# Between layer 0's experts and the convolution: the order of value product, turned tiles, weight splits and small loads is changed

### What does this kernel compute?

```python
def mixer_cd(x, hist_c, hist_d, w_in, conv_c_w, conv_c_b, ln_c_g, ln_c_b, conv_d_w, w_out):
    h = jnp.einsum('ntd,de->nte', x, w_in)
    glu = h[..., :D_C] * jax.nn.sigmoid(h[..., D_C:2 * D_C])
    cc, new_hist_c = causal_dwconv(glu, hist_c, conv_c_w)
...
for l in range(DEPTH):
...
    kp = mem_project(mem_prompt, w_k[l])
    vp = mem_project(mem_prompt, w_v[l])
...
    hp = layer_norm(DN_ALPHA * hp + hier_moe(hp, *moe_w), ln_g[l, 2], ln_b[l, 2])
    hs = layer_norm(DN_ALPHA * hs + hier_moe(hs, *moe_w), ln_g[l, 2], ln_b[l, 2])
```

### What was edited?

TensorE takes the value parts 0 and 1, turns tiles 0 and 1, then part 2, tiles 2 and 3, the first half of part 3 (memory rows 0 to 127), the last tile, and the second half of part 3; group 0 of the gate product is made whole, behind the history transposes. The keys and values get two row buffers each; GpSimd's queue stores the keys behind the last fetch of expert rows, and ScalarE's queue the values. The small rows are loaded to another place in the arena, ahead of the copies of the keys. Gate weights 0 and 1 are split between the turned tiles, and 2 and 3 behind them (their low halves behind the history copies). The waits that protect the buffers move accordingly.

```diff
--- before.py
+++ after.py
@@ -356,7 +356,7 @@
         mem_rows = area(0, 2048, "p (m n) -> p m n", m=MT)
         kv_rows = [area(4074 + 1024 * i, 1024) for i in range(2)]
         memT = area(0, 2048, "p (k n) -> p k n", k=KC)
-        kv2_rows = [area(4352 + 1024 * i, 1024) for i in range(2)]
+        kv2_rows = [area(at + 1024 * i, 1024) for at in (4352, 7680) for i in range(2)]
 
         ZW, SW = HIST + SEQ, HIST + TS
         ZL = ZW + NB * SW
@@ -376,9 +376,9 @@
         CL = CW + NB * CSW
         gluT = area(0, G4 * CL, "p (g n) -> p g n", g=G4)
         acc = area(3256, G4 * TOK, "p (g n) -> p g n", g=G4)
-        c_rows = area(3256, 1024, "p (j n) -> p j n", 4 * HC, j=2)
-        d_rows = area(4280, 512, p=NB * HDD)
-        tap_rows = area(4792, 512, p=CROWS)
+        c_rows = area(2048, 1024, "p (j n) -> p j n", 4 * HC, j=2)
+        d_rows = area(3072, 512, p=NB * HDD)
+        tap_rows = area(3584, 512, p=CROWS)
         DW, DSW = HDD + SEQ, HDD + TS
         DL = DW + NB * DSW
         cxT = area(5432, G4 * DL, "p (g n) -> p g n", g=G4)
@@ -605,10 +605,9 @@
                     if wait_kv:
 
                         if key[1]:
-                            sp.wait_ge(sig("tails_stored"), 16 * (1 + NB + 2 * MT))
-                        else:
-                            for par in range(2):
-                                sp.wait_ge(sig(f"kv_stored{par}"), 16 * MT)
+                            sp.wait_ge(sig("tails_stored"), 16 * (1 + NB + MT))
+                        for par in range(2):
+                            sp.wait_ge(sig(f"kv_stored{par}"), 16 * (MT + key[1]))
                     wait_release(sp, i_raw)
                     for dst, part in src(raw[i_raw % RING][:, :]):
                         sp.dma_start(dst, part).then_inc(sig(f"raw_landed{i_raw % RING}"), 16)
@@ -1327,11 +1326,11 @@
                 pe.transpose(ps[0:1, 0, 0:1], ident[0:1, 0:1], ident[0:1, 0:1]).then_inc(sig("plain_used"), 1)
                 pe.wait_ge(sig("mem2_hi"), past("mem2_hi") + MT)
 
-                def memory_part(name, q):
+                def memory_part(name, q, parts=range(MT)):
 
                     i = RAW[(name, q)]
                     pe.wait_ge(sig(f"raw_landed{i % RING}"), LANDED[i])
-                    for m in range(MT):
+                    for m in parts:
                         if name == "wv1" and q == 0:
                             pe.wait_ge(sig("kv_copied"), 2 * MT + m + 1)
                         for kk in range(2):
@@ -1341,21 +1340,24 @@
                                                start=(q == 0 and kk == 0), stop=(q == 3 and kk == 1))
                         if q == 3 and m == 0:
                             mm.then_inc(sig("kv2_mm"), 1)
-                    mm.then_inc(sig("plain_used"), 1)
+                    if MT - 1 in parts:
+                        mm.then_inc(sig("plain_used"), 1)
+
+                def turned(t):
+                    to_columns(f"moe{l}", t, rows(t), h[:, t, :], lambda: pe.wait_ge(sig(f"moe{l}_row"), past(f"moe{l}_row") + t + 1))
 
                 for q in range(4):
                     memory_part("wk1", q)
                 memory_part("wv1", 0)
-                for t in range(TILES):
-                    if t < 3:
-                        memory_part("wv1", t + 1)
-                    if t == LASTT - 1:
-                        pe.wait_ge(sig("kv_copied"), 4 * MT)
-                    if t == LASTT:
-                        pe.wait_ge(sig(f"moe{l}_hi"), past(f"moe{l}_hi") + 3)
-                        pe.wait_ge(sig(f"moe{l}_lo"), past(f"moe{l}_lo") + 3)
-                        half_columns("glu", "wglu", 0)
-                    to_columns(f"moe{l}", t, rows(t), h[:, t, :], lambda: pe.wait_ge(sig(f"moe{l}_row"), past(f"moe{l}_row") + t + 1))
+                memory_part("wv1", 1)
+                turned(0)
+                turned(1)
+                memory_part("wv1", 2)
+                turned(2)
+                turned(3)
+                memory_part("wv1", 3, (0,))
+                turned(4)
+                memory_part("wv1", 3, (1,))
 
             def conv_layer():
 
@@ -1370,7 +1372,9 @@
                         mm = pe.transpose(ps[:, 6 + j, g * P:g * P + 4 * HC], c_rows[:, j, g * P:(g + 1) * P], ident[0:4 * HC, 0:4 * HC])
                 mm.then_inc(sig("hist1_tr"), 1)
                 pe.wait_ge(sig("moe0_hi"), past("moe0_hi") + TILES)
-                half_columns("glu", "wglu", 1)
+                column_product("glu", "wglu", 0, 0, 0)
+                pe.wait_ge(sig("kv_copied"), 4 * MT)
+                column_product("glu", "wglu", 0, 1, 1)
 
                 for g in range(1, G4):
                     if g == 1:
@@ -1603,7 +1607,7 @@
 
             def attention(l):
 
-                act.wait_ge(sig("tails_stored"), 16 * (1 + NB + l * (2 * MT + 3 + NB)))
+                act.wait_ge(sig("tails_stored"), 16 * (1 + NB + l * (MT + 3 + NB)))
                 for u in range(4):
                     if u == 3:
                         key_copy(l, 0)
@@ -1742,7 +1746,6 @@
 
                 for par in range(2):
                     act.wait_ge(sig(f"y{par}_stored"), 16 * EXPERTS // 2)
-                act.wait_ge(sig("moe0_combined"), past("moe0_combined") + TILES)
                 small = sig("small_landed1")
                 act.dma_start(c_rows, a["state_conv_c"][0].rearrange("(j b) i n -> (b i) j n", j=2)).then_inc(small, 16)
                 act.dma_start(d_rows, a["state_conv_d"][0].rearrange("b i n -> (b i) n")).then_inc(small, 16)
@@ -1822,33 +1825,33 @@
                     act.wait_ge(sig("mem2_tr"), past("mem2_tr") + m + 1)
                     act.activation(memT[:, :, m * P:(m + 1) * P], pair_chunks(C_ + m), ACT.Copy).then_inc(sig("mem2_hi"), 1)
 
-                def memory_rows(w, name, out):
-
-                    for m in range(MT):
-                        n = 2 * MT + MT * w + m
-                        if m == 0:
-                            act.wait_ge(sig("kv2_mm"), past("kv2_mm") + w + 1)
-                        else:
-                            act.wait_ge(sig("plain_used"), PLAIN[(name, 3)] + 1)
-                        if w:
-                            act.wait_ge(sig("tails_stored"), 16 * (1 + NB + MT))
-                        elif m == 0:
-                            for par in range(2):
-                                act.wait_ge(sig(f"y{par}_stored"), 16 * EXPERTS // 2)
-                        act.activation(kv2_rows[m], pair_flat(m), ACT.Copy).then_inc(sig("kv_copied"), 1)
-                        act.wait_ge(sig("kv_copied"), n + 1)
-                        act.dma_start(out[1, 0, m * P:(m + 1) * P].rearrange("m h c -> m (h c)"), kv2_rows[m]).then_inc(sig("tails_stored"), 16)
-
-                memory_rows(0, "wk1", o_memk)
-                for t in range(TILES):
-                    if t == 3:
-                        memory_rows(1, "wv1", o_memv)
-                        for g in range(G4):
-                            make_hi(("wglu", g))
-                    if t == LASTT:
-                        act.wait_ge(sig("tails_stored"), 16 * (1 + NB + 2 * MT))
-                        conv_small()
-                    columns_hi(f"moe{l}", t, rows(t))
+                def memory_rows(w, name, m):
+
+                    n = MT * w + m
+                    if m == 0:
+                        act.wait_ge(sig("kv2_mm"), past("kv2_mm") + w + 1)
+                    else:
+                        act.wait_ge(sig("plain_used"), PLAIN[(name, 3)] + 1)
+                    act.activation(kv2_rows[n], pair_flat(m), ACT.Copy).then_inc(sig("kv_copied"), 1)
+                    if w:
+                        act.wait_ge(sig("kv_copied"), 2 * MT + n + 1)
+                        act.dma_start(o_memv[1, 0, m * P:(m + 1) * P].rearrange("m h c -> m (h c)"), kv2_rows[n]).then_inc(sig("tails_stored"), 16)
+
+                conv_small()
+                memory_rows(0, "wk1", 0)
+                memory_rows(0, "wk1", 1)
+                columns_hi(f"moe{l}", 0, P)
+                columns_hi(f"moe{l}", 1, P)
+                make_hi(("wglu", 0))
+                columns_hi(f"moe{l}", 2, P)
+                columns_hi(f"moe{l}", 3, P)
+                make_hi(("wglu", 1))
+                act.wait_ge(sig(f"moe{l}_combined"), past(f"moe{l}_combined") + TILES)
+                memory_rows(1, "wv1", 0)
+                columns_hi(f"moe{l}", LASTT, NS)
+                memory_rows(1, "wv1", 1)
+                make_hi(("wglu", 2))
+                make_hi(("wglu", 3))
 
 
         @block.vector
@@ -2352,7 +2355,7 @@
                     if n < TILES:
                         normalise(tag, n, m, hv, summed, gb[0:m, 0, :], tag)
 
-            def combine(l, lo_keys):
+            def combine(l):
                 tag = f"moe{l}"
                 for t in range(TILES + 1):
                     if t < TILES:
@@ -2367,15 +2370,18 @@
                         m, hv = rows(t - 1), h[0:rows(t - 1), t - 1, :]
```

(27 more changed lines are left out.)

### Where does the old version spend its time?

One profiled execution on the slowest core, in us unless ns is written; L12 is line 12 of the kernel. 1 busy time (PEld: TensorE's weight loads), 2 busy tenths in 40 slices (PEclk: granted clock), 3 DMA queues, 4 the chain that ended last, 5 costly groups with the idle time before them and its releaser, 6 DMA issues.

```text
span 1588.8 us, 22177 instructions
## 1 busy us (share of the span) xinstructions
PE 1467.3 (92%) x8615; PEld 1200.9 (76%) x8615; DVE 1087.7 (68%) x1329; ACT 707.5 (45%) x649; POOL 216.3 (14%) x326
## 2 busy tenths in 40 slices
PE   6899999999799999998989987998897899999985
PEld 5787888867678888885489966797676688888862
DVE  3625661356599999993669996703556798999945
ACT  3433121432367777771132123214403577777730
POOL 1110120002211111112300012200012011111113
PEclk9999999999899999999989999999999899999998
DMA  9520084244479999995662101552616599999964
GB/s 335 203 111 1 32 266 186 80 186 168 168 269 404 384 387 377 375 350 213 214 198 81 54 1 42 178 195 80 265 64 244 197 379 382 373 363 377 371 257 170
DMA packets 107139, 356.76 MB, mean 225 GB/s; under 512 B 12537, under 2 KB 42265, under 8 KB 90145
## 3 DMA queue, kind: packets, MB, share of 16 engines
q1 hardware_dynamic: 87952, 312.89, 53.2%
q0 software_dynamic: 15552, 38.98, 6.5%
q10 hardware_dynamic: 3553, 3.73, 0.8%
HBM read 343.33 MB, written 28.72 MB: 234 GB/s over the span
## 4 chain that ended last, share of the span: by engine, by line
PE 74%; DVE 14%; DMA 3%; ACT 3%; issue 3%; POOL 1%; ACTq 1%; SPq 0%; POOLq 0%; DVEq 0%
PE ps L1196 33%; PE ps L729 13%; PE ps L760 8%; PE ps L1339 3%; DVE wlo L1862 2%; PE ps L1182 2%; PE ps L1025 2%; PE ps L1047 2%; DVE arena L2409 2%; PE ps L1000 2%; PE ps L779 2%; DVE gb L2409 2%; DVE xlo L1865 1%; DVE bn L1875 1%; DVE wlo L2098 1%
## 5 line engine op out<-in xcount | busy, mean ns | idle before, releaser
L2098 DVE TENSOR_TENSOR wlo<-raw,whi 128x2048 fp32r<-128x2048 f32 x128 | 289.9, 2286 | 25.6 <-ACT whi L1658 25.4
L1196 PE MATMUL ps<-whi,xhi 128*128 128x512 f32 x768 | 292.0, 407 | 13.5 <-issue 5.4
L1196 PE MATMUL ps<-wlo,xhi 128*128 128x512 f32 x768 | 284.4, 397 | 0.0
L1196 PE MATMUL ps<-whi,xlo 128*128 128x512 f32 x768 | 284.4, 397 | 0.0
L1658 ACT ACTIVATE whi<-raw 128x2048 fp32r<-128x2048 f32 x128 | 242.9, 1919 | 33.2 <-PE ps L1196 30.3
L1196 PEld LDWEIGHTS ps<-whi,xhi 128*128 128x128 f32 x768 | 144.3, 191 | 45.8 <-issue 8.5
L1196 PEld LDWEIGHTS ps<-wlo,xhi 128*128 128x128 f32 x768 | 146.5, 191 | 34.6
L1196 PEld LDWEIGHTS ps<-whi,xlo 128*128 128x128 f32 x768 | 146.7, 191 | 33.0
L2098 DVE TENSOR_TENSOR wlo<-arena,whi 128x2048 fp32r<-128x2048 f32 x64 | 146.4, 2287 | 23.1 <-ACT whi L1658 23.1
L1865 DVE TENSOR_TENSOR xlo<-ps,xhi 128x1024 fp32r<-128x1024 f32 (+2 forms) x108 | 107.3, 996 | 67.0 <-ACT xhi L1478 26.6
L1862 DVE TENSOR_TENSOR wlo<-raw,whi 128x2048 fp32r<-128x2048 f32 x48 | 108.5, 2286 | 64.8 <-ACT whi L1473 64.6
(11 more groups left out here) (345 smaller groups left out, 2212.4 us busy)
## 6 DMA issues: line engine op xcount, KB each, us to landing
raw<-in_w_up_dram SPq DMA_DIRECT2D x66, 1024.0 KB, 7.9
arena<-in_w_gate_dram SPq DMA_DIRECT2D x60, 1024.0 KB, 8.0
raw<-in_w_down_dram SPq DMA_DIRECT2D x60, 1024.0 KB, 7.5
raw<-in_w_k_dram SPq DMA_DIRECT2D x8, 1024.0 KB, 7.9
raw<-in_w_v_dram SPq DMA_DIRECT2D x8, 1024.0 KB, 10.7
raw<-in_w_q_dram SPq DMA_DIRECT2D x8, 1024.0 KB, 9.0
whi_rows<-in_cache_mem_k_dram SPq DMA_DIRECT2D x8, 1024.0 KB, 5.1
raw<-in_w_o_dram SPq DMA_DIRECT2D x8, 1024.0 KB, 7.3
```

The costliest lines, as they stand in the source:

```text
L1196: mm = pe.matmul(ps[:, bank + half, :], x[:, k, :], w[s][:, at:at + 512], start=(k == 0 and n == 0), stop=(k == 2 * k_unit - 1 and n == 2))
L2098: dve.tensor_tensor(wlo[s % RING][:, :], moe_raw[moe_slot(l, k)], whi[s % RING][:, :].bitcast(F32), ALU.subtract).then_inc(sig("lo_made"), 1)
```

### How fast was the old version?

| | before |
|---|---|
| device time, median of 3 runs (lowest to highest) | 1587.84 us (1585.67 to 1588.02) |
| the profiled execution's own time | 1590.81 us |
| its span | 1588.8 us |
| busy: TensorE, VectorE, ScalarE, GpSimd | 92%, 68%, 45%, 14% |
| chain that ended last, by engine | TensorE 74%, VectorE 14%, DMA 3%, ScalarE 3%, issue 3% |
| mean granted TensorE clock | 0.97 |

### What did the forecast say?

TensorE was taken to bound the changed stretch, through stalls rather than arithmetic. Work of 55.3, 4.3, at most 1.8 and 12.0 us without waits gained 12.2 us, less about 1 us: 1576.5 us forecast, range 1572 to 1583.

### Faster or slower?

New time over old: 0.9920, so faster.

| | before | changed |
|---|---|---|
| device time, median of 4 runs (lowest to highest) | 1587.57 us (1585.67 to 1588.02) | 1577.45 us (1570.88 to 1578.30) |
| ratio of the times, 95% interval | | 0.9920 (0.9901 to 0.9939) |
| the profiled execution's own time, its span | 1590.81, 1588.8 us | 1570.88, 1567.8 us |
| mean granted TensorE clock of it | 0.970 | 0.982 |

The change makes the kernel 0.8% faster, 10.1 us by the medians; the interval stands for 9.7 to 15.7 us. The profiled execution of the changed kernel is the shortest of its four; the other three took 1576.71 to 1578.30 us at a clock of 0.972 to 0.974. So the two spans, 21.0 us apart, do not give the worth of the change; the stretch of the change is compared instead.

A forecast was written before the change was run, and what follows sets the result against it.

The forecast's parts named there:

- The sum: From the first memory matmul through the first gate product: TensorE without waits ends at 809.1 us instead of 821.36, gaining 12.2 us.
- The clock: First gate product: halves of 8.57 and 7.54 us at granted clocks averaging 0.90 and 0.78 after waits; priced at 12.0 us.
- The deduction of 1 us: About 1 us taken off the 12.2 us gain for small loads beside the expert-row gather and the later fourth gate weight.
- the late fourth weight: Fourth gate weight: its buffer comes free some 2 us later, and VectorE takes its split just ahead of the gating.
- The way to the other side: Small loads and key stores delay gathered rows and fourth weight over 12 us, splits hold up gating: 1592 us; slower 0.05.

### Why was the prediction right?

The main cause: TensorE had idled 7.38 us in the stretch between layer 0's experts and the convolution, and the mean granted clock there was 0.92; in the changed kernel it neither waits nor slows, and the same work (282 TensorE records of the profile in either kernel) takes 73.23 instead of 85.61 us. Of the 12.38 us between them, 11.74 are still there some 370 us later, because VectorE's gating (the multiplication by the sigmoid), which waits for the gate product, starts 12.37 us sooner; by the medians the kernel gained 10.1 us.

- **The sum.** The forecast added up TensorE's work without a wait, at the durations of the full clock: 55.3 us of memory product, 4.3 of turns, at most 1.8 of history transposes, 12.0 of the first gate product, 73.4 us in all. The changed kernel's chain has 55.4, 4.1, 1.7 and 12.04 us, in all 73.23. The method was to price all matmuls of the stretch at the rate that they reach where TensorE is kept busy, and to ask of each wait whether other work fits into it. (The forecast's 128 "matmuls" of the memory product are records: by the kernel's loops it is 64 float32 matmuls, and each leaves two of 0.432 us. The sum is not touched.)
- **The clock was rightly counted as part of the wait.** The two halves of the gate product took 16.1 us before, and the forecast priced them at 12.0, since the same product takes that where nothing precedes it but matmuls. In the kernel before with extra matmuls laid into TensorE's waits, 14, 16 and 4 of them, the halves took 6.02 us each at a granted clock of 1.00 (2.4 GHz), with the same share of the DMA engines in use beside them (0.98 and 0.93); so neither their order nor the loads had made them slow, and making group 0 whole gains nothing by itself at that clock. In the changed kernel with the four weight splits put back behind the value copies, TensorE waited 4.27 us, and the first gate group behind took 14.67 us at a mean clock of 0.82, between the two levels of 1.2 and 2.4 GHz. So one wait was paid twice: in idle time, and in slow matmuls behind it. The Trainium skill (TensorE: Matmul & The Clock Gate, What's actually happening) says of the array's clock that "the default state is throttled, and activity releases the throttle"; these traces agree (0.92 with the waits, 1.00 without).
- **None of three parts can be left out.** In the changed kernel, the splits put back behind the copies cost 6.9 us of the stretch (1583.55 us in all, the kernel before 1588.48 beside it), TensorE's old order 8.0 (1586.41 against 1588.48), the late small loads 17.6 (1594.26 against 1590.15). They add up to more than the 12.4 us of gain, because each is a condition and not a share: TensorE runs through only when copies, splits and small rows are all out of its way. The forecast did not name the parts' prices, and what the separate row buffers and the key stores on GpSimd's queue are worth is not shown.
- **The deduction of 1 us was not needed in the stretch.** It was taken for the small loads beside the gather and for the late fourth weight. Both happened. VectorE's first addition of gathered rows began 12.8 us behind the first memory matmul, where the kernel before had 9.4; with the small rows alone issued late it was 9.0, so the early small loads are what delays the gather. The fourth weight kept ScalarE waiting 3.66 us. Neither reached TensorE, whose only listed wait from the memory product to the gate groups lies ahead of the first memory matmul, and VectorE, done with the fourth split, still waited 3.07 us until its gating could start.
- **The way to the other side** was that the early small loads and key stores delay the gathered rows and the fourth weight by over 12 us, so that VectorE's splits hold up the gating. The gathered rows came 3.4 us later, and the gating was not held up. Loads can cost the whole gain by another way, which the forecast did not price: with the small rows issued late, the last of them landed 9.77 us behind its issue, TensorE itself waited 14.4 us, and the kernel took 1594.26 us against 1590.15 before the change.
- **The size.** 1576.5 us was forecast and 1577.45 us measured. That they agree to 1 us is in part luck: the stretch gained 12.4 us where 11.2 had been counted on, the medians fell by only 10.1, and the four runs of the changed kernel lie 7.4 us apart. The two spans differ by 21.0 us, which is not the change's worth: 3.5 us of it lie ahead of the first memory matmul, where nothing was moved, and 5.1 us behind the stretch. The stretch itself is not special to this fast run: with the splits put back (mean clock 0.974) and with the small rows late (0.970), the memory product took 41.47, 6.87 and 3.44 us and pairs of turns 1.75 us up to the wait, as in the profiled run of the changed kernel. The other runs of the changed kernel took some 6 to 7 us more than the profiled one, at a lower mean clock. Where in those runs the clock fell was not profiled.

### What carries over to other kernels?

Price a wait of TensorE with the slow matmuls behind it, and look both for work that can be laid into the wait (here value parts, one of them cut in two) and for a way to shorten it (here the early splits): neither was enough alone. Extra matmuls to hold the clock gave back 4.1 us in the gate product here and nothing in the whole time. When an engine is made to arrive sooner, list all that it meets there and when that was asked for: loads that were hidden in the old order (no wait) cost 14.4 us in the new one. Judge a gain of this size by the stretch in the trace and by medians, not by two spans.

### What did the runs show of the hardware?

- A product of two 128x128 float32 tiles (the extra matmuls) left two records of TensorE and took 0.223 us at the full clock, twice the 0.11 us of a 128x128 transpose. A 128x512 float32 matmul of the memory product left two records as well, 0.432 us each.
- A small load is not soon there for being small: 2 KB took 9.77 us to land behind 480 KB of histories and two 512 KB stores in the same queue, while the weight queue's packets took 56.4% and that queue's 21.7% of the DMA engines' time between 790 and 812 us. The Trainium skill (DMA: Bandwidth & Descriptors, Queues, rings and completion order) says that each DMA engine takes turns between the queues that have work; no run here isolates that.
- Filling TensorE's waits with extra matmuls raised the stretch's clock to 1.00. With 14, 16 and 4 of them the stretch was 2.66 us shorter, and yet the median lay 5.5 us above the kernel before; seven of ten runs had a lower mean clock over the whole run (0.968 to 0.972) than the three short ones (0.975 to 0.977). Why is open.
